# An encoder layer on eight cores: the second norm's rows finished by VectorE, stored by token, and transposed by the MLP's loads

**Trace summary.** How to read it: one execution, slowest core, us unless ns; L and a number is a source line. 1 busy time by engine, 2 the same in 40 slices (tenths; PEclk the granted TensorE clock), 3 DMA queues, 4 the chain that set the end, 5 groups by cost and what they waited for, 6 DMA issues and landing times.

```text
span 2565.9 us, 44549 instructions; the slowest of 8 cores (2545.9 to 2565.9 us)
## 1 busy us (share of the span) xinstructions
PE 2492.5 (97%) x14524; PEld 1193.3 (47%) x14524; DVE 1296.5 (51%) x2102; ACT 1134.5 (44%) x1968; POOL 383.5 (15%) x452
## 2 busy tenths in 40 slices
PE   6998999999999999999998999999999999999999
PEld 3553444444444445555554444444444444444444
DVE  4775568887655445655666867641322313132231
ACT  5775677777676764565552222340211202021120
POOL 2221000000000012232335655500000000000000
PEclk9999999999999999999999999999999999999999
DMA  7789765564344577667687999792020111202010
GB/s 171 168 186 159 153 142 126 119 136 116 100 110 111 165 217 190 175 195 233 207 261 243 287 309 320 247 321 73 16 77 25 58 42 42 82 9 74 25 41 34
DMA packets 225890, 369.79 MB, mean 144 GB/s; under 512 B 37956, under 2 KB 164164, under 8 KB 219236
## 3 DMA queue, kind: packets, MB, share of 16 engines
q1 hardware_dynamic: 190868, 294.04, 36.7%
q0 software_dynamic: 34800, 72.89, 15.4%
HBM read 282.40 MB, written 148.96 MB: 168 GB/s over the span
## 4 chain that ended last, share of the span: by engine, by line
PE 87%; DMA 8%; ACT 2%; issue 1%; DVE 1%; SPq 1%; POOL 0%; ACTq 0%; DVEq 0%; POOLq 0%
PE p_b L1070 17%; PE p_b L1059 17%; PE p_b L976 15%; PE p_b L1012 11%; PE p_b L1009 6%; PE p_b L1024 5%; PE p_b L850 4%; PE p_b L1036 3%; PE p_b L803 3%; PE p_b L990 2%; DMA sGT<-t_gob 2%; DMA y<-t_xr 1%; DMA sQB<-t_sst 1%; DMA t_gr<-sGT 1%; DMA t_wt<-w_mem_kv 1%
## 5 line engine op out<-in xcount | busy, mean ns | idle before, releaser
L976 PE MATMUL p_b<-t_hT,t_wt 128*128 128x512 bf16 x2112 | 502.6, 382 | 11.3 <-DVE t_sst L1258 10.2
L1192 ACT ACTIVATE t_rl<-p_b 128x512 f32<-128x512 f32 x256 | 152.7, 597 | 673.7 <-PE p_b L1059 673.7
L1059 PE MATMUL p_b<-t_h2Tt,t_wup 128*128 128x512 bf16 x2048 | 443.5, 379 | 0.0
L1070 PE MATMUL p_b<-t_wdn,t_upT 128*128 128x512 bf16 x2048 | 443.3, 379 | 0.0
L1012 PE MATMUL p_b<-t_hT,t_wt 128*128 128x512 bf16 x1536 | 363.7, 382 | 6.8 <-ACT t_tgb L1157 6.8
L976 PEld LDWEIGHTS p_b<-t_hT,t_wt 128*128 128x128 bf16 x2112 | 205.9, 98 | 256.2 <-issue 19.2
L1407 DVE TENSOR_TENSOR t_upT<-t_rl 128x512 bf16<-128x512 f32 x256 | 177.1, 692 | 269.8 <-ACT t_rl L1192 269.8
L1070 PEld LDWEIGHTS p_b<-t_wdn,t_upT 128*128 128x128 bf16 x2048 | 200.4, 98 | 241.6
L1059 PEld LDWEIGHTS p_b<-t_h2Tt,t_wup 128*128 128x128 bf16 x2048 | 200.3, 98 | 241.2
L1413 DVE TENSOR_TENSOR t_x<-p_b,t_x 128x512 f32<-128x512 f32 x64 | 44.3, 692 | 391.3 <-PE p_b L1070 391.3
L1157 ACT ACTIVATE t_tgb<-p_b,t_par 128x512 f32<-128x512 f32 x192 | 132.0, 687 | 198.8 <-PE p_b L1012 186.2
(11 more groups left out here) (109 smaller groups left out, 2672.5 us busy)
## 6 DMA issues: line engine op xcount, KB each, us to landing
sGT<-t_gob POOLq DMA_DIRECT2D x192, 128.0 KB, 3.8
t_gr<-sGT SPq DMA_DIRECT2D x64, 384.0 KB, 10.9
t_xt<-x SPq DMA_DIRECT2D x32, 512.0 KB, 6.3
t_xr<-x SPq DMA_DIRECT2D x32, 512.0 KB, 10.2
y<-t_xr SPq DMA_DIRECT2D x32, 512.0 KB, 11.3
t_x<-y SPq DMA_DIRECT2D x32, 512.0 KB, 4.5
y<-t_x SPq DMA_DIRECT2D x32, 512.0 KB, 2.9
t_wt<-w_in POOLq DMA_DIRECT2D x15, 1024.0 KB, 14.4
```

The lines of the kernel that those rows point to most:

```text
L976: h = pe.matmul(bank[b][:, :], lhsT=w[:, kc, u.wcol:u.wcol + 128], rhs=src[:, kc, :], **st)
L1059: h = pe.matmul(bank[b][:, :].rearrange("p (s q) -> p s q", s=4), lhsT=wup[:, kc, c * 128:(c + 1) * 128], rhs=h2Tt[t % 2][:, :, kc, :], st ...
L1070: h = pe.matmul(bank[b][:, :], lhsT=upT[:, c, s * 128:(s + 1) * 128], rhs=wdn[:, c, half * 512:(half + 1) * 512], start=c == 0, stop=c == 31)
L1192: act.activation(out=rl[n % 2][:], in_=bank[n % 3][:, :], func=AF.Relu).then_inc(s_relu, 1)
```

**Starting point.**

- time, median of 3 runs: 2573.81 us (2571.68 to 2575.25)
- span of the profiled execution, slowest core: 2565.9 us (all cores 2545.9 to 2565.9 us)
- PE busy: 2492.5 us, 97%
- DVE busy: 1296.5 us, 51%
- ACT busy: 1134.5 us, 44%
- POOL busy: 383.5 us, 15%
- PE's share of the chain that ended last: 87%; DMA 8%

**Task.**

```python
def rms_norm(x, gain):
    xf = x.astype(jnp.float32)
    y = xf * lax.rsqrt(jnp.mean(xf * xf, axis=-1, keepdims=True) + EPS) * gain.astype(jnp.float32)
    return y.astype(x.dtype)

def encoder_layer(x, mem, ...):
    ...
    y_br = jnp.einsum('nsbc,bcd->nsbd', branches, w_branch)            # (N, S, 3, D)
    gates = jax.nn.sigmoid(gate_logits.reshape(n, s, N_BRANCH, D_MODEL) + b_gate)
    x = x + jnp.sum(gates * y_br, axis=2) @ w_out

    # squared-ReLU MLP
    h2 = rms_norm(x, g_mlp)
    x = x + jnp.square(jax.nn.relu(h2 @ w_up)) @ w_down
    return x
```

**Change tried.** ScalarE's scaled copy and TensorE's transposes go. VectorE multiplies the row by its reciprocal root and by the gain in one `scalar_tensor_tensor`; the gain is loaded once into all 128 partitions (`gml`, 512 KB on chip). SyncE stores the row as it lies, tokens in rows, to `sH2`; the MLP's load transposes it on the way to the chip. In the list VectorE's operation of row j-1 stands ahead of row j's w_out step, where the transposes stood behind it. The buffers of the row become a ring of four; the MLP's input has a plain layout of channels by 512 tokens.

```diff
-        h2 = ring("h2_", 2, [128, D], BF16, 182, 2)
-        sqj3 = place("sqj3", [128, D], BF16, 186)
-        h2s = ring("h2s", NHS, [128, 8, 128], BF16, 188, 2)
+        gml = place("gml", [128, D], F32, 182)
+        h2 = ring("h2_", NH2, [128, D], BF16, 186, 2)
+        sqj3 = place("sqj3", [128, D], BF16, 194)
...
-        h2Tt = [place("h2Tt0", [128, 4, 8, 128], BF16, 198), place("h2Tt1", [128, 4, 8, 128], BF16, 186)]
+        h2Tt = [place("h2Tt0", [128, 8, TT], BF16, 198), place("h2Tt1", [128, 8, TT], BF16, 186)]
...
         for j in range(n_rows):
             t, s = divmod(j, 4)
+            if j >= 1:
+                put("h2n", j - 1)
             put("wout", t, s)
-            if j >= 1:
-                put("h2tr", j - 1)
             merge_step()
...
-                if t == 0 and c == 2:
-                    put("h2tr", n_rows - 1)
+                if t == 0 and c == 0:
+                    put("h2n", n_rows - 1)
                     put("h2store", n_rows - 1)
...
-                elif kind == "h2tr":
-                    j, = key
-                    b = 6 + j % 2
-                    q.wait_ge(s_h2, j + 1)
-                    free_bank(b)
-                    for kc in range(8):
-                        h = pe.transpose(out=bank_t[b][:, kc, :], in_=h2[j % 2][:, kc * 128:(kc + 1) * 128],
-                                         identity=ident[:])
-                    h.then_inc(s_h2tr, 1)
-                    freed[b] = [(s_h2c, j + 1)]
...
-                        h = pe.matmul(bank[b][:, :].rearrange("p (s q) -> p s q", s=4), lhsT=wup[:, kc, c * 128:(c + 1) * 128],
-                                      rhs=h2Tt[t % 2][:, :, kc, :], start=kc == 0, stop=kc == 7)
+                        h = pe.matmul(bank[b][:, :], lhsT=wup[:, kc, c * 128:(c + 1) * 128], rhs=h2Tt[t % 2][:, kc, :],
+                                      start=kc == 0, stop=kc == 7)
...
-                    q.wait_ge(s_h2tr, max(j - 1, 0))
-                    q.wait_ge(s_rs3, j + 1)
-                    act.activation(out=h2[j % 2][:], in_=x, func=AF.Copy, scale=st3[:, 2, j:j + 1]).then_inc(s_h2, 1)
...
-                elif kind == "h2tr":
+                elif kind == "h2n":
                     j, = key
-                    q.wait_ge(s_h2st[j % NHS], 16 * (j // NHS))
-                    q.wait_ge(s_h2tr, j + 1)
-                    dve.tensor_tensor(out=h2s[j % NHS][:], in0=bank_t[6 + j % 2],
-                                      in1=par[:, P_GMLP:P_GMLP + 8].unsqueeze(2).to_broadcast([128, 8, 128]),
-                                      op=ALU.mult).then_inc(s_h2c, 1)
+                    q.wait_ge(s_gml, 16)
+                    q.wait_ge(s_h2st[j % NH2], 16 * (j // NH2))
+                    q.wait_ge(s_rs3, j + 1)
+                    dve.scalar_tensor_tensor(out=h2[j % NH2][:], in0=xr[j % NXR][:], scalar=st3[:, 2, j:j + 1], in1=gml[:],
+                                             op0=ALU.mult, op1=ALU.mult).then_inc(s_h2, 1)
...
+                elif kind == "gload":
+                    q.wait_ge(s_pv, len(steps))
+                    sp.dma_start(out=gml[:], in_=gr_d[2:3, :].to_broadcast([128, D])).then_inc(s_gml, 16)
...
-                    q.wait_ge(s_h2c, j + 1)
-                    sp.dma_start(out=H2T[j // 4, :, j % 4, :], in_=h2s[j % NHS][:].rearrange("p c t -> p (c t)")
-                                 ).then_inc(s_h2st[j % NHS], 16)
+                    q.wait_ge(s_h2, j + 1)
+                    sp.dma_start(out=H2[128 * j:128 * (j + 1), :], in_=h2[j % NH2][:]).then_inc(s_h2st[j % NH2], 16)
...
-                    sp.dma_start(out=h2Tt[t % 2][:].rearrange("p s c t -> p s (c t)"), in_=H2T[t]).then_inc(s_hl[t % 2], 16)
+                    sp.dma_start(out=h2Tt[t % 2][:], in_=H2[TT * t:TT * (t + 1), :], transpose=True).then_inc(s_hl[t % 2], 16)
```

More of the change, by code:

```diff
@@ L47 @@
 NXR = 4
-NHS = 3
+NH2 = 4
 W_HALVES = ("qa", "kb0")
@@ L246, in build_program @@
     ws_d = dt_in("ws_tab", [128, 2, 4, 64], BF16)
+    gr_d = dt_in("g_rows", [3, D])
     y_d = nc.dram_tensor("y", [NT, D], F32, kind="ExternalOutput").ap()
@@ L257, in build_program @@
     RD = dt_s("sRD", [NTT, 4, TT], F32)
-    H2T = dt_s("sH2T", [NTT, 128, 4, 8 * 128])
+    H2 = dt_s("sH2", [NT, D])
     WU = dt_s("sWU", [D, 4096])
@@ L578, in build_program @@
             put("grow", m)
+        put("gload")
         for j in range(NXR):
@@ L733, in build_program @@
         s_gr = sems("s_gr", NG)
-        s_xr, s_y3, s_h2st = sems("s_xr", NXR), sems("s_y3", NXR), sems("s_h2st", NHS)
-        s_y, s_yg, s_z1, s_z, s_wa, s_res, s_sq3, s_ln3, s_rs3, s_h2, s_h2tr, s_h2c = (sem("s_" + n) for n in
-            ("y", "yg", "z1", "z", "wa", "res", "sq3", "ln3", "rs3", "h2", "h2tr", "h2c"))
+        s_xr, s_y3, s_h2st = sems("s_xr", NXR), sems("s_y3", NXR), sems("s_h2st", NH2)
+        s_y, s_yg, s_z1, s_z, s_wa, s_res, s_sq3, s_ln3, s_rs3, s_h2, s_gml = (sem("s_" + n) for n in
+            ("y", "yg", "z1", "z", "wa", "res", "sq3", "ln3", "rs3", "h2", "gml"))
         s_wup, s_wdn = sems("s_wup", 4), sems("s_wdn", 4)
@@ L1189, in scalar_program @@
                     n = 32 * t + c
+                    q.wait_ge(s_sq3, n_rows)
                     q.wait_ge(s_upt, max(n - 1, 0))
@@ L1403, in vector_program @@
                         ring_landed(q, s_y3, n_rows)
-                    elif n == 28:
-                        q.wait_ge(s_h2tr, n_rows)
                     q.wait_ge(s_relu, n + 1)
@@ L1806, in make_in_maps @@
                   w_up=f(w_up).reshape(D, 4096), w_down=f(w_down).reshape(4096, D),
-                  params=params, ident=ident)
+                  params=params, ident=ident,
+                  g_rows=np.stack([f(g_mix).reshape(D), f(g_mem).reshape(D), f(g_mlp).reshape(D)], 0))
     xp, xs, mp, ms = f(x_prompt), f(x_sample), f(mem_prompt), f(mem_sample)
```

**After the run.** Run time stayed within half a per cent, down by 0.42%.

The changed kernel takes 2563.75 us (median), the kernel before 2573.81 us in the same comparison; the ratio is 0.9958, with a 95% interval of 0.9944 to 0.9971. It is faster by 0.4%. The medians and ratios here leave out executions in which the granted clock of one die fell, which happened to either kernel.

The account below looks back on a forecast made before the run. The prediction took TensorE, nearly without gaps, to bound the merge stage, with transfers ending waits until 1500 us. Sum: 2573.8 - 9 (transposes) + 2 (last four rows) + 1 (load stall), so 2568 us; range 2560 to 2594 us.

Parts of the forecast that it names:

- the main reason: Merge stage: TensorE runs nearly without gaps; removing eight transposes of 0.45 us a row takes off 14.4 us over 32 rows.
- a stall: Start of the MLP: TensorE waits about 1 us for the first transposing load, issued 13.6 us before it is needed.
- the early rows: Merge rows up to 1500 us: y stores and gate-row loads end the waits, so a faster TensorE only waits longer.
- The step on lost gain: Merge stage, 1435 to 1670 us: only about 9 us of the 14.4 us of transposes are on the path.
- the later rows: Middle merge rows: VectorE's new operation falls into the time of the w_out matmuls; DMA was named only to 1500 us.
- The last four rows: End of merge stage: new operation precedes next additions and waits for ScalarE; about 0.5 us more a row, 2 us in all.
- The transposing load: MLP input, 1 MB a tile: 14 to 15 us to land, against 7.7 us plain; free up to about 1.7 times plain.
- the way to a slower kernel: MLP start: load takes five times plain, 38 us; TensorE stands 25 us; time about 2592 us; chance of slower overall 0.32.
- The row operation: VectorE in the merge rows: one multiplication by row scale and gain, estimated at 1.2 to 1.5 us.

**Why the prediction held, and where its steps missed.**

The forecast was 2568 us, 6 us less than before, in a range of 2560 to 2594 us; 2563.75 us was measured, 10.1 us less. The stages that the change touches show 7.5 us of it; the rest is not explained. The direction and the main reason were right. That the sum came so near is partly luck: it held a stall that did not come, left out the load of the gain, denied the early rows a gain for the wrong reason, and leaned on a change of the store that it did not count.

**The main cause.** TensorE paces the rows of the merge stage, and the eight transposes, 0.45 us a row, stood in that pace. With eight transposes a row put back on TensorE, and nothing else undone, the stretch from the first w_out matmul to the MLP went from 256.6 to 267.4 us, and the time to 1.0003 of the kernel before. That is the whole gain, and more: 10.8 us in the stretch. In the changed kernel itself the gain stands in the twenty middle rows, which fell from 181.9 to 172.7 us, by 0.45 us a row.

**What it hung on, and the prediction did not see.** The row blocks are now stored as one run of 256 KB in DRAM; before, they went out in pieces of 2 KB that lay 8 KB apart. With the stride put back, and TensorE as light as in the change, the stretch took 261.6 us (265.8 us before), and the time was 1.0000 of before, to within 4 us. With the old store and one transpose of eight in the old kernel the stretch took 261.7 us. So the light TensorE alone is worth about 4 us of the stretch; the other 5 us come through only because the transfers keep up: with the stride VectorE waits 13.9 us a core for transfers in it, without it 2.2 us. While the transfer engines were always busy they moved 320 GB/s instead of 297 GB/s in the 40 us from 1440 us on, and 321 instead of 308 GB/s over 120 us. The Trainium skill ("DMA: Bandwidth & Descriptors", section "Latency and other measured facts") states that large power-of-two row pitches in DRAM, which it measured from 512 KiB to 8 MiB, slow copies, and advises a padded pitch or contiguous tiles. The runs agree in direction at a pitch of 8 KB, at which the rate over 120 us fell by 4%; why, no run here shows.

**The step on lost gain had the wrong cause.** Of 14.4 us of transposes the prediction counted 9 us as being on the path, because transfers ended the chain's waits until 1500 us and "a faster TensorE only waits longer" there. The stretch did shrink by 9.2 us, but that is the balance of all terms in it, for which the prediction had about 6 us. In the kernel before, rows 1 to 6 stood 9.1 us apart on every core, to within 0.2 us, which is TensorE's own pace: the transfers in the chain made them no longer. After the change no transfer stands in the chain between 1435 and 1670 us. What swallowed the gain in the first seven rows was VectorE: in three of them it multiplies 128x2048 elements for branch B (2.8 us) and then makes the new row (2.3 us) ahead of the next row's additions, and a pair of rows stays at 18.2 us (18.1 us before). With that multiplication halved the pair took 17.3 us. So the early rows gave almost nothing (0.4 us), as predicted, for another reason than predicted; transfers were the danger in the later rows, where the prediction saw none, and the contiguous store removed most of it.

**The last four rows.** The prediction took 0.5 us more a row, 2 us in all, since VectorE waits for ScalarE's square, logarithm and exponential before the next additions. The wait is there, 1.94 us before the row operation, and additions end 4.4 us apart instead of alternately 3.9 and 4.3 us. From row 28's w_out to the MLP the slowest core needed 16.64 us, against 16.36 us before (1656.91 to 1673.55 us, and 1661.36 to 1677.72 us): 0.3 us more. But four sets of transposes, 0.61 and 0.45 us in turn, have left these rows as well. The last two, in the chain of the kernel before (start us, us):

```profile
1673.38 0.61 PE p_b L1047 x8
...
1677.44 0.45 PE p_b L1047 x8
```

With these 2.1 us VectorE's new work cost about 2.4 us there, an estimate from the two figures. The term was sized about right; that its balance is nearly nothing comes from transposes that the prediction had in part counted among its 9 us.

**The transposing load.** The prediction took 14 to 15 us from issue to landing, a stall of 1 us, and named 38 us as the way to a slower kernel. Over all cores it landed in 8.1 us (7.0 to 10.3 us), the plain load of before in 7.1 us, and there was no stall. With plain loads in the changed kernel the stretch of the rows and the MLP kept their 256.6 and 883.8 us. The Trainium skill ("Advanced Engine Details and Errata", section "X-Bar Transpose (TRN2)") states that transposing transfers are as fast as regular ones. By that rule there is no stall; the traces agree on that, and nearly on the speed, at 8.1 us against 7.1 us.

**The row operation** was estimated at 1.2 to 1.5 us. It takes 1.28 us with no addition of GpSimd beside it, and 1.77 us in the median of those that have one.

**A term that was left out.** The gain's load into 128 partitions, 512 KB, shares the start of the merge stage with the first gate rows. That start grew from 32.2 to 34.4 us; with the load issued seven merge steps later it was 32.9 us (one run). On the other side the MLP gained 0.5 us, the transposes of the last row; with the transposes put back it took its old 884.3 us.

**What to carry to other kernels.**

Work taken off the engine that sets the pace is worth what the next limit leaves of it: here transfers would have taken back more than half in that stretch, had the same change not also made the stored block contiguous in DRAM. Where a stretch runs with its transfer engines always busy, look at the layout of each store and load before you trust a sum of engine times. A transfer that stands in the chain of waits need not cost anything: compare the distance of the rows with the pace of the engine first. And a new operation in an in-order queue costs its time ahead of what stands behind it: look for the rows in which something long already stands there.

**What the hardware showed that was not expected.**

A transposing load of 1 MB from DRAM lands in 8.1 us, where a plain one took 7.0 to 7.1 us (medians over all cores), but its issue occupies SyncE's queue for 5.8 us instead of 0.4 us. Near the end of the rows this held back stores: on the slowest core that of row 28, whose additions ended at 1661.7 us, went out at 1665.5 us. The time did not move: the stages are the same with plain loads.

VectorE's row operation and GpSimd's additions are slower side by side. Over the eight cores, the 42 row operations with no addition of GpSimd beside them took 1.28 us each, the 214 with one 1.59 to 2.29 us. On the slowest core, all executions (ns, min/median/max):

```profile
L1383 DVE SCALAR_TENSOR_TENSOR t_h<-t_xr,t_st,t_gml x32: 1280/1768/2285, 1426.4 to 1678.0; 128x1024 bf16<-128x1024 f32 x32
```

and the changed kernel's timeline in a middle row, where GpSimd's addition takes 1.27 us ahead of the row operation and 2.06 us beside it:

```profile
1591.52 1.27 POOL L1487 TENSOR_TENSOR t_zT<-t_tb,t_tb 128x512 bf16<-128x512 f32 x1
...
1593.33 1.77 DVE L1383 SCALAR_TENSOR_TENSOR t_h<-t_xr,t_st,t_gml 128x1024 bf16<-128x1024 f32 x1
...
1594.16 2.06 POOL L1487 TENSOR_TENSOR t_zT<-t_tb,t_tb 128x512 bf16<-128x512 f32 x1
```

The Trainium skill ("Advanced Engine Details and Errata", section "Mode Summary") states that VectorE's second port to on-chip memory is shared with GpSimd, and that GpSimd's instructions and those of VectorE that use both ports block each other. These durations would fit it; whether the row operation runs in such a mode, no run here shows, and none took the two engines apart.
